# A fourth pair of projection chunks as a 7-product duo, with the attention beside it moved earlier and its result laid out later

## The chip, the cores and the metric

The kernel runs on one core of one Trainium2 chip. The metric is the device time of one execution in microseconds. Before the change it is 2509.84 us, the median of three runs (2509.01 to 2510.19).

## What is computed

256 tokens of width 2048 pass through two transformer blocks in float32. The first has a state-space and a sparse-attention mixer and a gated feed-forward layer. The second is the one that the change touches:

```
h = rms_norm(x, norm_mix_pre)
a_q, a_f, a_i, a_g, b_q, b_k, b_v, b_f, g_a, g_b = split(h @ w_in)
y_a = hgrn2_mixer(a_q, a_f, a_i, a_g, lb, norm_w) @ w_up_a
y_b = fox_mixer(b_q, b_k, b_v, b_f + b_fox_f) @ w_up_b
merged = sigmoid(g_a) * y_a + sigmoid(g_b) * y_b
x = x + rms_norm(merged @ w_o, norm_mix_post)
x = x + rms_norm((silu(gate) * up) @ w_ffn_down, norm_ffn_post)   # of rms_norm(x, norm_ffn_pre)
```

`fox_mixer` is causal attention whose logits carry the running sum of the log of forget gates b_f; `hgrn2_mixer` is a gated linear recurrence. g_a and g_b are 2048 columns wide each, so four chunks of 512 columns each.

## The kernel before

**Units and items.** `plan` lists the work of TensorE as *items* (one chunk of 512 weight columns, as "2ga0") made of *units*: 890 tiles of weights of 512 KB, two K-chunks of 128 by 512 columns each. A plain chunk over K = 2048 is 8 units. The second block's items around the change are, with their first unit: 2bk1 473, 2bv0 481, 2bv1 489, the thin 2bf 497 (8 columns of forget gates), 2ga0 498, 2ga1 506, 2ga2 514, 2ga3 522, 2gb0 530, 2gb2 546, then 2ua0 to 2ua3 at 562, 566, 570 and 574 (up projection of the recurrence's result), 2ub0 to 2ub3 (that of the attention's) and 2o0 to 2o3.

**One unit.** Each float32 operand is split in a rounded high part and a low rest. A product is three matmuls: x low by w high, x high by w high, x high by w low (`three`, line 695). A plain unit is 12 matmuls. SP loads a raw tile (`raw`, 5 buffers), ScalarE rounds it into `whi`, VectorE subtracts into `wlo` (4 slots). ScalarE and VectorE run up to three units ahead of TensorE; each engine's program is a fixed list, written by a generator of its own that walks the items (`walk`) and between units takes one step of a side generator (`side`, `running`): recurrence (`hgrn`), attention (`fox`), layout of results (`o_tiles`, `blocks_o`), operand sums.

**Duos.** Two chunks with the same operand can be one item of 16 units, a *duo*. Before, the mixer of the second block has three: 2ai0, 2gb0 and 2gb2 (`MIXED`, line 18); the feed-forward layers have more. In three of the eight pairs of K-chunks (`SEVEN`) a 2 by 2 block product is formed with 7 products instead of 8: 21 matmuls instead of 24. For it VectorE and ScalarE make sums of blocks of x once (`operand_sums`, line 2319: sums on VectorE, rounding on ScalarE, low part on VectorE, one round for each of the three pairs), sums of weights in each such pair, and corrections when the duo's last matmul is done (`corrected`, `gated`). The sums of x are shared by 2gb0 and 2gb2, and their VectorE part is made during 2ga3; it waits until TensorE is done with the eighth unit before the duo.

**PSUM.** There are eight banks. An item takes four, two or one, and a list `place` gives its first bank; a duo uses the four from `place` for results and the other four for the seven products. The rule is this (lines 521 to 526):

```
if it["kind"] == "duo" or nm[1:3] == "fd" and nm[5] == "0" or nm == "2ua0":
    b0 = 0 if b0 >= 4 else 4
else:
    b0 = 0 if nm[1:] == "fd2_1" or nm in ("2ag0", "2ua1") else b0 ^ 2
```

Before, that gives 2gb0 4, 2gb2 0, 2ua0 4, 2ua1 0, 2ua2 2.

**Results laid out.** The results of recurrence (chunks o0, o1) and attention (o2, o3) must be transposed to feed the up items. Blocks of 32 go through memory: SP writes a chunk to `blocks` (line 3091) and reads it back (line 3098, four reads), VectorE does one `STREAM_TRANSPOSE` of 1024 columns for it (line 2465), and 16 tiles are then split into high and low parts by ScalarE and VectorE (`o_tiles`). SP's list holds these four trips at fixed places between weight loads; o2 and o3 stand five units before 2gb2 and at its start, as units of loads, which are issued ahead of their use.

Of the kernel before, what the change touches and what calls it, by code (L numbers as in the profile page):

```python
# [16 lines left out]
DOWN = [3, 5]  # L17
MIXED = ["ai0", "gb0", "gb2"]
NRAW = 5
# [27 lines left out]
def plan(ins):  # L47
# [59 lines left out]
    for n, nm in enumerate(names):  # L107
        if nm in MIXED:
            duo("2" + nm, [ins["w_in2"][n + a] for a in range(2)], SEVEN, "x")
            continue  # L110
        if names[n - 1] in MIXED:
            continue
        chunk("2" + nm, ins["w_in2"][n], "feat" if nm[:2] in ("af", "aq", "bq", "bk") else "tok")
        if nm == "bv1":
            item("2bf", ins["w_n2"], "thin", [list(range(KT))], 8)
# [63 lines left out]
def build(nc, ins, out):  # L179
# [13 lines left out]
    with ctx:  # L193
# [251 lines left out]
        for n in range(4):  # L445
            chunks[f"o{n}"] = (len(chunks), end["2bf"] + 8 + 8 * n if n < 2 else first["2gb2"] + (-5, 0)[n - 2], (s_oa, 2) if n < 2 else (s_fin, 8),
                               scr[:, :, n * 512:n * 512 + 512])
# [48 lines left out]
        def thin_slot(it):  # L496

            n = it["nc"]
            w = spare[:, 0, 1:3, :].rearrange("p a b -> p (a b)") if n == 64 else hhi[:, 0, :]
            w = w.rearrange("p (k n) -> p k n", k=KT)  # L500
            return w[:, :, 0:n], w[:, :, n:2 * n], w
# [25 lines left out]
        def with_sums(nm):  # L527

            if nm[2:] in ("u0", "u4", "u8") or nm in ("2aq1", "2ga3"):
                return items[[it["name"] for it in items].index(nm) + 1]  # L530
# [8 lines left out]
        def sums_of_x(it):  # L539

            if in_mixer(it):
                return it["name"][2] if it["name"][2] == "i" else "g"
            return it["op"]
# [63 lines left out]
        def tensor(e):  # L607
# [631 lines left out]
            def fox():  # L1239
                while done[0] < end["2bf"] + 6:  # L1240
                    yield
                on.wait_ge(*ev["2bv1"])
                on.wait_ge(*ev["2bk1"])
# [80 lines left out]
            walk(["2aq0", "2aq1", "2ai0"])  # L1324
            side = hgrn()
            walk(["2ag0", "2ag1", "2bq0", "2bq1", "2bk0", "2bk1", "2bv0", "2bv1", "2bf"], side)
            side = chain(side, fox())
            walk(["2ga0", "2ga1", "2ga2"], side)
            assert next(side, side) is side
            walk(["2ga3", "2gb0", "2gb2"])  # L1330
            walk([f"2u{x}{c}" for x in "ab" for c in range(4)])
# [6 lines left out]
        def scalar(e):  # L1338
# [174 lines left out]
            def gate(it):  # L1513

                if in_mixer(it):
                    n = int(it["name"][3])
                    for c in range(2):
                        on.wait_ge(s_cc, 2 * it["dg"] + c + 1)
                        for tb in range(2):
                            o = ai[:, tb, c * 512:c * 512 + 512] if it["name"] == "2ai0" else gab[1][:, n + c, tb, :]  # L1520
                            m = act(o, o, ACT.Copy if it["name"] == "2ai0" else ACT.Sigmoid, scale=rsB[:, tb:tb + 1])
                    m.then_inc(ev[it["name"]][0], 1)
                    return
                on.wait_ge(s_cc, 2 * it["dg"] + 1)
# [16 lines left out]
            def operand_sums(it):  # L1541

                for j in range(len(it["sevens"])):
                    if it["op"] == "h":
                        yield from later(3 + j)
                    on.wait_ge(s_sf, sums_at(it) + j + 1)
                    act(Sx[sums_of_x(it)][j][:, 0], Sfh if it["op"] == "h" else Sf[int(it["name"][0])][j]).then_inc(s_sxh, 1)
                    yield
                    yield
# [296 lines left out]
            def fox():  # L1846
                while done[0] < end["2bf"] + 6:
                    yield
                on.wait_ge(s_oa, 1)
# [6 lines left out]

            def o_tiles():
                for k in range(0, 16, 2):
                    on.wait_ge(s_bt2, chunks["o1" if k < 8 else f"o{k // 4}"][0] + 1)
# [94 lines left out]
            walk(["2ai0"])  # L1954
            side = hgrn()
            walk(["2ag0", "2ag1", "2bq0", "2bq1", "2bk0", "2bk1", "2bv0", "2bv1", "2bf"], side)
            side = chain(side, fox())
            walk(["2ga0", "2ga1", "2ga2"], side)
            assert next(side, side) is side
            walk(["2ga3"], operand_sums(with_sums("2ga3")))  # L1960
            walk(["2gb0"])
            side = chain(later(3), o_tiles())
            walk(["2gb2", "2ua0"], side)
            assert next(side, side) is side
            walk([f"2u{x}{c}" for x in "ab" for c in range(4)][1:])
            walk(["2o0", "2o1"])
# [6 lines left out]
        def vector(e):  # L1973
# [189 lines left out]
            def after(nm, it, banks):  # L2163
# [63 lines left out]
                elif nm == "2bf":  # L2227
                    running.append(forget_gates())
                    for n in range(2):
                        running.append(blocks_o(n, 14 + 8 * n))  # L2230
                elif kind == "ua":
# [31 lines left out]
            def corrected(it):  # L2263
# [55 lines left out]
            def operand_sums(it):  # L2319

                _, s_l, row = fill_of(it["name"])
                hi_t, lo_t = (hhi, hlo) if it["op"] == "h" else (xhi, xlo)
                on.wait_ge(s_unit, it["first"] - (8 if it["op"] == "x" else KT))
                if it["op"] == "x" and it["name"][0] == "2":
                    on.wait_ge(s_keep, 16 if in_mixer(it) else 48)
                for j, p in enumerate(it["sevens"]):
                    if it["op"] == "h":
                        yield from later(3 + j)
                        on.wait_ge(s_sxl, sums_at(it) + j)
                    af, sf = (Afh, Sfh) if it["op"] == "h" else (Af[int(it["name"][0])][j], Sf[int(it["name"][0])][j])  # L2330
                    on.wait_ge(s_l, row + 2 * p + 2)
                    if it["op"] == "x":
# [703 lines left out]
            walk([f"2u{x}{c}" for x in "ab" for c in range(4)][1:])
            walk([f"2o{c}" for c in range(4)])
# [282 lines left out]
```

## Time and profile before

| | us |
|---|---|
| median of three runs | 2509.84 (2509.01 to 2510.19) |
| the profiled execution | 2507.63 |
| its span in the profile | 2505.8 |
| TensorE busy | 2491.9 (99%) |
| VectorE busy | 2019.2 (81%) |
| ScalarE busy | 1379.7 (55%) |

The durations below are from the one profiled execution, so sums are made against its 2507.63 us. The granted clock of TensorE is full speed (1.00) in every stretch shown.

### The profile page before, as it was taken

The page shows a single profiled execution, that of the slowest core. Times are in us where ns is not written, and L with a number is a line of the kernel's source. Part 1 is how long each engine was busy: PE and PEld are TensorE (multiplying, and loading weights), DVE is VectorE, ACT ScalarE, POOL GpSimd, SP SyncE. Part 2 cuts the span into 40 slices and gives each one's busy share as a digit, 9 for nine tenths or more (in the row PEclk, how much of TensorE's full clock was granted, in tenths as well). Part 3 has the DMA queues.
Part 4 walks back from the last instruction along what each step waited for, and adds up shares of the span by engine and source line. Part 5 has one row for each costly group of instructions (what it writes and reads, how often), then busy time and mean ns, then how long its engine had stood idle before and what let it go on. Part 6 is the DMA issues. An engine that isn't in the chain of part 4 may idle for free.

```text
span 2505.8 us, 33910 instructions
## 1 busy us (share of the span) xinstructions
PE 2491.9 (99%) x13197; PEld 2073.5 (83%) x13197; DVE 2019.2 (81%) x2526; ACT 1379.7 (55%) x1793; POOL 53.7 (2%) x68
## 2 busy tenths in 40 slices
PE   9999999999999999999999999999999999999998
PEld 9878878888888888888888888788878888888887
DVE  6787777998899889777878557866689988998886
ACT  5575645555555555566555455634555555554553
POOL 0161000000000000000000000000000000000000
PEclk9999999999999999999999999999999999999999
DMA  8554557676757675776655556776576766677665
GB/s 307 181 161 123 170 164 237 214 253 202 234 185 252 195 242 179 244 224 203 210 175 168 162 176 198 220 260 212 183 257 201 242 221 215 195 236 226 207 200 188
DMA packets 175855, 521.37 MB, mean 208 GB/s; under 512 B 17296, under 2 KB 50320, under 8 KB 174384
## 3 DMA queue, kind: packets, MB, share of 16 engines
q1 hardware_dynamic: 175552, 519.07, 64.6%
q8 instruction: 104, 1.70, 0.3%
q14 instruction: 55, 0.45, 0.1%
q10 hardware_dynamic: 144, 0.15, 0.0%
HBM read 495.68 MB, written 23.07 MB: 207 GB/s over the span
## 4 chain that ended last, share of the span: by engine, by line
PE 94%; DVE 3%; ACT 1%; issue 1%; DMA 0%; SPq 0%; DVEq 0%; ACTq 0%
PE ps L629 93%; PE ps L633 1%; DVE wlo L1980 1%; DVE h L1980 1%; ACT whi L1345 1%; DVE scr L1980 0%; DVE h L1983 0%; DVE spare L1980 0%; DMA blocks<-scr 0%; DVE scr L1983 0%; ACT L1345 0%; ACT W L1345 0%; DMA raw<-in_gu 0%; DMA raw<-in_w_in 0%; ACT scr L1345 0%
## 5 line engine op out<-in xcount | busy, mean ns | idle before, releaser
L1980 DVE TENSOR_TENSOR wlo<-raw,whi 128x1024 fp32r<-128x1024 f32 x884 | 1026.0, 1173 | 389.4 <-ACT whi L1345 385.2
L1345 ACT ACTIVATE whi<-raw 128x1024 fp32r<-128x1024 f32 x884 | 877.0, 1014 | 568.4 <-PE ps L629 530.4
L629 PE MATMUL ps<-whi,xx 128*128 128x512 f32 x3380 | 1044.7, 390 | 0.0
L629 PEld LDWEIGHTS ps<-whi,xx 128*128 128x128 f32 x3380 | 631.4, 188 | 131.2 <-issue 1.4
L629 PE MATMUL ps<-wlo,xx 128*128 128x512 f32 x1690 | 658.6, 390 | 2.1 <-DVE wlo L1980 2.1
L629 PEld LDWEIGHTS ps<-wlo,xx 128*128 128x128 f32 x1690 | 317.1, 188 | 70.8 <-DVE wlo L1980 4.9
L629 PE MATMUL ps<-whi,hhi 128*128 128x512 f32 (+1 forms) x862 | 333.3, 387 | 0.0
L629 PE MATMUL ps<-wlo,hhi 128*128 128x512 f32 (+1 forms) x859 | 332.6, 387 | 0.4 <-DVE wlo L1980 0.4
L629 PE MATMUL ps<-whi,hlo 128*128 128x512 f32 (+1 forms) x856 | 332.8, 389 | 0.1
L629 PE MATMUL ps<-xx,whi 128*128 128x512 f32 (+1 forms) x1088 | 310.8, 372 | 0.0
L629 PEld LDWEIGHTS ps<-xx,wlo 128*128 128x128 f32 x960 | 180.4, 188 | 36.9
L629 PE MATMUL ps<-xx,wlo 128*128 128x256 f32 x960 | 199.1, 279 | 0.0
L629 PEld LDWEIGHTS ps<-wlo,hhi 128*128 128x128 f32 x859 | 161.3, 188 | 33.8 <-DVE wlo L1980 0.8
L629 PEld LDWEIGHTS ps<-whi,hhi 128*128 128x128 f32 x862 | 161.9, 188 | 32.6
L629 PEld LDWEIGHTS ps<-whi,hlo 128*128 128x128 f32 x856 | 160.7, 188 | 33.5 <-PE ps L629 0.5
L629 PEld LDWEIGHTS ps<-xx,whi 128*128 128x128 f32 x1088 | 166.4, 189 | 3.1 <-issue 2.0
L1345 ACT ACTIVATE spare<-h 128x1024 fp32r<-128x1024 f32 (+1 forms) x77 | 78.7, 1030 | 116.8 <-DVE h L1980 102.3
L1345 ACT ACTIVATE spare<-scr 128x1024 fp32r<-128x1024 f32 (+1 forms) x75 | 77.6, 1041 | 110.7 <-DVE scr L1980 97.8
L629 PE MATMUL ps<-spare 128*128 128x512 f32 (+2 forms) x520 | 130.4, 390 | 0.3 <-DVE spare L1980 0.3
L629 PEld LDWEIGHTS ps<-spare 128*128 128x128 f32 x520 | 97.4, 188 | 21.2 <-DVE spare L1980 1.6
L1980 DVE TENSOR_TENSOR spare<-h,spare 128x1024 fp32r<-128x1024 f32 (+1 forms) x77 | 88.2, 1184 | 0.5 <-ACT spare L1345 0.4
L1980 DVE TENSOR_TENSOR spare<-scr,spare 128x1024 fp32r<-128x1024 f32 (+1 forms) x75 | 86.8, 1198 | 0.5 <-ACT spare L1345 0.4
(237 smaller groups left out, 2005.7 us busy)
## 6 DMA issues: line engine op xcount, KB each, us to landing
raw<-in_gu SPq DMA_DIRECT2D x352, 512.0 KB, 4.3
raw<-in_w_in SPq DMA_DIRECT2D x256, 512.0 KB, 3.6
raw<-in_dn SPq DMA_DIRECT2D x176, 512.0 KB, 4.2
raw<-in_w_out SPq DMA_DIRECT2D x32, 512.0 KB, 3.6
W<-blocks SPq DMA_DIRECT2D x128, 128.0 KB, 3.8
raw<-in_w_up SPq DMA_DIRECT2D x32, 512.0 KB, 4.5
raw<-in_w_o SPq DMA_DIRECT2D x32, 512.0 KB, 4.2
blocks<-h SPq DMA_DIRECT2D x16, 512.0 KB, 5.1
```

Source lines behind the costliest of these rows:

```text
L629: return e.matmul(o, l, r, start=start, stop=stop, skip_group_check=skip)
L633: return e.transpose(o, i, C("ident")[0:k, 0:k])
L1345: return e.activation(o, i, f, **kw)
L1980: return e.tensor_tensor(o, a, b, op)
```

## The change

Four things change, all in the second block.

1. 2ga2 and 2ga3 become one duo, 2ga2, of 16 units (514 to 529) with seven products in three of its eight pairs. The sums of x, now shared by 2ga2, 2gb0 and 2gb2, are made after the attention has ended and lie in a part of `h` (`Afm`, `Sfm`); VectorE starts them when TensorE is done with the fourth unit before the duo.
2. 2bf stands before 2bv0 and 2bv1 (unit 481), and `fox` follows `hgrn` without a gate of its own; only its products with the values wait for 2bv1. The first matmul of the attention's scores moves from unit 507 to 499, the last of its values from 517 to 509.
3. The trips of o2 and o3 through memory move from 5 units before and 0 units behind the first of 2gb2 to 11 and 16 units behind it (SP's loads are ahead of TensorE, so their transposes on VectorE now stand in 2ua1 and 2ua2). Eight of the 16 tiles stay in 2gb2, eight go to 2ua0 to 2ua2. o0 and o1 leave one unit later in SP's list, and their transposes stand in the splits of 2ga2.
4. The thin weights of 2bf use another third of `hhi`, and the packing of the weights follows.

The diff, cut to its core:

```diff
-MIXED = ["ai0", "gb0", "gb2"]
+MIXED = ["ai0", "ga2", "gb0", "gb2"]
...
-        if nm == "bv1":
+        if nm == "bk1":
             item("2bf", ins["w_n2"], "thin", [list(range(KT))], 8)
...
+        Afm = two(h[:, 1, 0:512])
+        Sfm = [h[:, 1, 512 + 512 * j:1024 + 512 * j].rearrange("p (s t) -> p s t", s=4) for j in range(len(SEVEN))]
...
-            chunks[f"o{n}"] = (len(chunks), end["2bf"] + 8 + 8 * n if n < 2 else first["2gb2"] + (-5, 0)[n - 2], (s_oa, 2) if n < 2 else (s_fin, 8),
+            chunks[f"o{n}"] = (len(chunks), end["2bv1"] + 9 + 8 * n if n < 2 else first["2gb2"] + (11, 16)[n - 2], (s_oa, 2) if n < 2 else (s_fin, 8),
...
             def fox():
-                while done[0] < end["2bf"] + 6:
-                    yield
-                on.wait_ge(*ev["2bv1"])
                 on.wait_ge(*ev["2bk1"])
...
                 def values(j, po, pt):
+                    on.wait_ge(*ev["2bv1"])
...
-            def o_tiles():
-                for k in range(0, 16, 2):
+            def o_tiles(a, z):
+                for k in range(a, z, 2):
...
-                on.wait_ge(s_unit, it["first"] - (8 if it["op"] == "x" else KT))
+                on.wait_ge(s_unit, it["first"] - (4 if in_mixer(it) else 8 if it["op"] == "x" else KT))
...
+                    if in_mixer(it):
+                        af, sf = Afm, Sfm[j]
...
-            side = hgrn()
-            walk(["2ag0", "2ag1", "2bq0", "2bq1", "2bk0", "2bk1", "2bv0", "2bv1", "2bf"], side)
-            side = chain(side, fox())
+            side = chain(hgrn(), fox())
+            walk(["2ag0", "2ag1", "2bq0", "2bq1", "2bk0", "2bk1", "2bf", "2bv0", "2bv1"], side)
+            side = chain(side, operand_sums(with_sums("2ga1")))
             walk(["2ga0", "2ga1", "2ga2"], side)
             assert next(side, side) is side
-            walk(["2ga3"], operand_sums(with_sums("2ga3")))
-            running.append(chain(blocks_o(2, 17), blocks_o(3, 5)))
+            running.append(chain(blocks_o(2, 33), blocks_o(3, 5)))
             walk(["2gb0"])
-            side = chain(later(3), o_tiles())
-            walk(["2gb2", "2ua0"], side)
+            walk(["2gb2"], chain(later(3), o_tiles(0, 8)))
+            side = chain(later(3), o_tiles(8, 16))
+            walk(["2ua0", "2ua1", "2ua2"], side)
```

**Where the sums of x stand on VectorE.** Before, the third sum and what follows up to the first seven-product pair of 2gb0 (`h<-xx` opens a sum of x, `wlo` is a split of weights, `tlow` or `spare` the low part of a sum; `s_x_sums_hi` and `s_hi` are ScalarE's):

```order
L1980 TENSOR_TENSOR h<-xx 128x512
L1983 SCALAR_TENSOR_TENSOR h<-h 128x128 [waits s_dve_own]
L1980 TENSOR_TENSOR h<-h 128x128
L1983 SCALAR_TENSOR_TENSOR h<-h 128x128 [waits s_dve_own]
L1980 TENSOR_TENSOR h<-h 128x128 [waits s_dve_own]
L1980 TENSOR_TENSOR wlo<-raw,whi 128x1024 [waits s_hi]
L1980 TENSOR_TENSOR tlow<-h,tlow 128x512 [waits s_x_sums,s_x_sums_hi]
L1980 TENSOR_TENSOR h<-raw 128x1024 [waits s_w_sums_lo,s_raw3,s_raw2]
L1980 TENSOR_TENSOR wlo<-raw,whi 128x1024 [waits s_hi] x2
```

After, the third sum stands behind the weight sums and splits of the duo's first seven-product pair, and right before the split of its fifth unit (u4):

```order
L1981 TENSOR_TENSOR h<-raw,h 128x512 [waits s_w_sums] x2
L1981 TENSOR_TENSOR wlo<-raw,whi 128x512 [waits s_hi]
L1981 TENSOR_TENSOR tlow<-h,xsum 128x1024 [waits s_w_sums_hi]
L1981 TENSOR_TENSOR tlow<-h,xsum 128x1024 [waits s_w_sums,s_w_sums_hi]
L1981 TENSOR_TENSOR h<-xx 128x512
L1984 SCALAR_TENSOR_TENSOR h<-h 128x128 [waits s_dve_own]
L1981 TENSOR_TENSOR h<-h 128x128
L1984 SCALAR_TENSOR_TENSOR h<-h 128x128 [waits s_dve_own]
L1981 TENSOR_TENSOR h<-h 128x128 [waits s_dve_own]
L1981 TENSOR_TENSOR wlo<-raw,whi 128x1024 [waits s_hi]
```

What moved: the last sum, which stood ahead of the whole first pair with seven products, now stands behind it.

**Where 2ua1 begins on TensorE.** Before (the last matmuls of 2ua0 and the first of 2ua1):

```order
L629 MATMUL ps<-wlo,xx 128x512
L629 MATMUL ps<-whi,xx 128x512 x2
L629 MATMUL ps<-wlo,xx 128x512
L629 MATMUL ps<-whi,xx 128x512 [waits s_hi,s_corrected]
L629 MATMUL ps<-whi,xx 128x512
L629 MATMUL ps<-wlo,xx 128x512 [waits s_lo]
```

After:

```order
L635 MATMUL ps<-wlo,xx 128x512
L635 MATMUL ps<-whi,xx 128x512 x2
L635 MATMUL ps<-wlo,xx 128x512
L635 MATMUL ps<-whi,xx 128x512 [waits s_hi,s_ev_dve]
L635 MATMUL ps<-whi,xx 128x512
L635 MATMUL ps<-wlo,xx 128x512 [waits s_lo]
```

What moved: the rule of `place` now gives 2ga2 4, 2gb0 0, 2gb2 4, 2ua0 0 and 2ua1 0, so 2ua1's first matmul waits for the VectorE multiply that reads 2ua0's banks (`s_ev_dve`) instead of the corrections of 2gb2 (`s_corrected`).

**What stands before that multiply on VectorE.** Before (`xx<-W,xx` is a tile of `o_tiles`, `W<-W,ps` the multiplies of 2ua0):

```order
L1980 TENSOR_TENSOR xx<-W,xx 128x256 [waits s_xhi]
L1980 TENSOR_TENSOR xx<-W,xx 128x256
L1980 TENSOR_TENSOR wlo<-raw,whi 128x1024 [waits s_hi] x2
L1980 TENSOR_TENSOR W<-W,ps 128x512 [waits s_ev_act,s_unit]
L1980 TENSOR_TENSOR W<-W,ps 128x512
```

After:

```order
L2468 STREAM_TRANSPOSE W<-W 128x1024 [waits s_blocks_read]
L1981 TENSOR_TENSOR wlo<-raw,whi 128x1024 [waits s_hi] x2
L1981 TENSOR_TENSOR xx<-W,xx 128x256 [waits s_xhi]
L1981 TENSOR_TENSOR xx<-W,xx 128x256
L1981 TENSOR_TENSOR W<-W,ps 128x512 [waits s_ev_act,s_unit]
L1981 TENSOR_TENSOR W<-W,ps 128x512
```

What moved: a transpose of a result chunk stands ahead of the two splits, and two tiles between the splits and the multiplies.

## Rows read from the trace of the kernel before

**Rows 1.** The page: busy time by engine; the chain that ended last.

```profile
PE 2491.9 (99%) x13197; PEld 2073.5 (83%) x13197; DVE 2019.2 (81%) x2526; ACT 1379.7 (55%) x1793; POOL 53.7 (2%) x68
...
PE 94%; DVE 3%; ACT 1%; issue 1%; DMA 0%; SPq 0%; DVEq 0%; ACTq 0%
```

**Rows 2.** TensorE's waits: line, releaser, us in total, times, longest.

```profile
PE ps L629 <- DVE wlo L1980: 3.0, 5, 1.0
```

**Rows 3.** Windows (2ga3, 2gb0, 2gb2, two feed-forward duos): busy us by engine, PEclk, DMA.

```profile
1533.41:1574.89 41.48, 41.48 (x185) 34.35 (x184) 36.87 (x38) 22.80 (x25) 0.00 (x0) 1.00 0.76 241
1574.89:1619.20 44.31, 42.55 (x185) 34.03 (x183) 40.88 (x50) 28.68 (x41) 0.00 (x0) 1.00 0.65 209
1886.00:1927.50 41.50, 41.50 (x185) 34.36 (x184) 39.64 (x44) 23.60 (x26) 0.00 (x0) 1.00 0.72 229
1511.65:1533.41 21.76, 21.76 (x98) 18.02 (x97) 14.17 (x25) 10.75 (x13) 0.00 (x0) 1.00 0.48 147
...
1842.94:1886.18 43.24, 42.59 (x184) 33.96 (x184) 40.92 (x45) 23.84 (x26) 0.00 (x0) 1.00 0.74 232
```

**Rows 4.** TensorE's timeline: start, us, operation, idle time before and its releaser.

```profile
1533.41 0.62 PE L629 MATMUL ps<-whi,xx 128*128 128x512 f32 x2
...
1534.09 0.62 PE L629 MATMUL ps<-whi,xx 128*128 128x512 f32 x2
...
1599.80 0.50 PE L629 MATMUL ps<-wlo,xx 128*128 128x512 f32 x1 [1.02 <-DVE wlo L1980]
...
1604.78 0.50 PE L629 MATMUL ps<-wlo,tlow 128*128 128x512 f32 x1 [0.57 <-DVE wlo L1980]
...
1629.85 0.39 PE L629 MATMUL ps<-wlo,xx 128*128 128x512 f32 x1
1630.08 0.62 PE L629 MATMUL ps<-whi,xx 128*128 128x512 f32 x2
```

**Rows 5.** SP's timeline in 2gb2 (DMAs issued: write of o3, reads back, weights).

```profile
1584.99 0.43 SPq L3091 DMA_DIRECT2D blocks<-scr  x1
1588.02 0.33 SPq L3068 DMA_DIRECT2D raw<-in_w_in  x1
1590.31 1.81 SPq L3098 DMA_DIRECT2D W<-blocks  x4
1592.22 12.31 SPq L3068 DMA_DIRECT2D raw<-in_w_in  x5
```

**Rows 6.** VectorE's timeline: sum of x before 2gb0, its first pair; a transpose.

```profile
1527.78 0.69 DVE L1980 TENSOR_TENSOR h<-xx 128x512 f32<-128x512 f32 x1
...
1531.17 1.23 DVE L1980 TENSOR_TENSOR wlo<-raw,whi 128x1024 fp32r<-128x1024 f32 x1 [1.65 <-ACT whi L1345]
1532.31 0.69 DVE L1980 TENSOR_TENSOR tlow<-h,tlow 128x512 fp32r<-128x512 f32 x1
1532.91 1.22 DVE L1980 TENSOR_TENSOR h<-raw 128x1024 f32<-128x1024 f32 x1
...
1536.32 1.42 DVE L1980 TENSOR_TENSOR h<-raw,h 128x512 f32<-128x512 f32 x2
...
1538.25 2.35 DVE L1980 TENSOR_TENSOR tlow<-h,xsum 128x1024 fp32r<-128x1024 f32 x2
...
1599.66 1.24 DVE L2465 STREAM_TRANSPOSE W<-W 128x1024 f32<-128x1024 f32 x1
```

**Rows 7.** ScalarE's timeline: the rounding behind that sum, and the next units' rounding.

```profile
1529.55 0.63 ACT L1345 ACTIVATE tlow<-h 128x512 fp32r<-128x512 f32 x1 [3.74 <-DVE h L1980]
1530.09 2.94 ACT L1345 ACTIVATE whi<-raw 128x1024 fp32r<-128x1024 f32 x3
```

**Rows 8.** VectorE's timeline at the end of 2ua0: two tiles, the two multiplies.

```profile
1626.25 0.76 DVE L1980 TENSOR_TENSOR xx<-W,xx 128x256 fp32r<-128x256 f32 x2
...
1630.28 1.29 DVE L1980 TENSOR_TENSOR W<-W,ps 128x512 f32<-128x512 f32 x2 [0.34 <-PE ps L629]
```

**Rows 9.** VectorE's timeline: the last read of the attention's banks.

```profile
1499.84 0.69 DVE L1980 TENSOR_TENSOR scr<-ps,sm 128x512 f32<-128x512 f32 x1
```

More of the change, by code:

```diff
@@ L498, in thin_slot @@
             n = it["nc"]
-            w = spare[:, 0, 1:3, :].rearrange("p a b -> p (a b)") if n == 64 else hhi[:, 0, :]
+            w = spare[:, 0, 1:3, :].rearrange("p a b -> p (a b)") if n == 64 else hhi[:, 2, :]
             w = w.rearrange("p (k n) -> p k n", k=KT)
@@ L527, in with_sums @@
         def with_sums(nm):
-            if nm[2:] in ("u0", "u4", "u8") or nm in ("2aq1", "2ga3"):
+            if nm[2:] in ("u0", "u4", "u8") or nm in ("2aq1", "2ga1"):
                 return items[[it["name"] for it in items].index(nm) + 1]
@@ L541, in sums_of_x @@
             if in_mixer(it):
-                return it["name"][2] if it["name"][2] == "i" else "g"
+                return "i" if it["name"][2] == "i" else "g"
             return it["op"]
@@ L554, in sums_at, with mixed_to @@
             return sums_from[it["name"][0], sums_of_x(it), it["name"][3] if it["op"] == "h" else ""]
+        def mixed_to(it, n):
+            return ai[:, :, n * 512:n * 512 + 512] if it["name"] == "2ai0" else gab[it["name"][2] == "b"][:, n, :, :]
         def t_parts(it, v):
@@ L1324, in tensor @@
             walk(["2aq0", "2aq1", "2ai0"])
-            side = hgrn()
-            walk(["2ag0", "2ag1", "2bq0", "2bq1", "2bk0", "2bk1", "2bv0", "2bv1", "2bf"], side)
-            side = chain(side, fox())
-            walk(["2ga0", "2ga1", "2ga2"], side)
+            side = chain(hgrn(), fox())
+            walk(["2ag0", "2ag1", "2bq0", "2bq1", "2bk0", "2bk1", "2bf", "2bv0", "2bv1"], side)
+            walk(["2ga0", "2ga1"], side)
             assert next(side, side) is side
-            walk(["2ga3", "2gb0", "2gb2"])
+            walk(["2ga2", "2gb0", "2gb2"])
             walk([f"2u{x}{c}" for x in "ab" for c in range(4)])
@@ L1519, in gate @@
                         for tb in range(2):
-                            o = ai[:, tb, c * 512:c * 512 + 512] if it["name"] == "2ai0" else gab[1][:, n + c, tb, :]
+                            o = mixed_to(it, n + c)[:, tb, :]
                             m = act(o, o, ACT.Copy if it["name"] == "2ai0" else ACT.Sigmoid, scale=rsB[:, tb:tb + 1])
@@ L1546, in operand_sums @@
                     on.wait_ge(s_sf, sums_at(it) + j + 1)
-                    act(Sx[sums_of_x(it)][j][:, 0], Sfh if it["op"] == "h" else Sf[int(it["name"][0])][j]).then_inc(s_sxh, 1)
+                    act(Sx[sums_of_x(it)][j][:, 0], Sfh if it["op"] == "h" else Sfm[j] if in_mixer(it) else Sf[int(it["name"][0])][j]).then_inc(s_sxh, 1)
                     yield
@@ L1846, in fox @@
             def fox():
-                while done[0] < end["2bf"] + 6:
-                    yield
                 on.wait_ge(s_oa, 1)
@@ L1954, in scalar @@
             walk(["2ai0"])
-            side = hgrn()
-            walk(["2ag0", "2ag1", "2bq0", "2bq1", "2bk0", "2bk1", "2bv0", "2bv1", "2bf"], side)
-            side = chain(side, fox())
+            side = chain(hgrn(), fox())
+            walk(["2ag0", "2ag1", "2bq0", "2bq1", "2bk0", "2bk1", "2bf", "2bv0", "2bv1"], side)
+            side = chain(side, operand_sums(with_sums("2ga1")))
             walk(["2ga0", "2ga1", "2ga2"], side)
             assert next(side, side) is side
-            walk(["2ga3"], operand_sums(with_sums("2ga3")))
             walk(["2gb0"])
-            side = chain(later(3), o_tiles())
-            walk(["2gb2", "2ua0"], side)
+            walk(["2gb2"], chain(later(3), o_tiles(0, 8)))
+            side = chain(later(3), o_tiles(8, 16))
+            walk(["2ua0", "2ua1", "2ua2"], side)
             assert next(side, side) is side
-            walk([f"2u{x}{c}" for x in "ab" for c in range(4)][1:])
+            walk([f"2u{x}{c}" for x in "ab" for c in range(4)][3:])
             walk(["2o0", "2o1"])
@@ L2228, in after @@
                     running.append(forget_gates())
+                elif nm == "2bv1":
                     for n in range(2):
-                        running.append(blocks_o(n, 14 + 8 * n))
+                        running.append(blocks_o(n, 15 + 8 * n))
                 elif kind == "ua":
@@ L2280, in corrected @@
                     for c, corr in enumerate((gt, hb)):
-                        o = ai[:, :, c * 512:c * 512 + 512] if it["name"] == "2ai0" else gab[1][:, n + c, :, :]
-                        tt(o, ps[:, b0 + 2 * c:b0 + 2 * c + 2, :], corr, ADD).then_inc(s_cc, 1)
+                        tt(mixed_to(it, n + c), ps[:, b0 + 2 * c:b0 + 2 * c + 2, :], corr, ADD).then_inc(s_cc, 1)
                     return
@@ L2910, in fox @@
             def fox():
-                while done[0] < end["2bf"] + 6:
-                    yield
                 k = [4]
@@ L2941, in fox, with o_tiles @@
                 yield from attend("a2", [(128 * (t[0] + 1), t[2]) for t in T2], N1, 1.0, foxw[0:2], fin)
-            def o_tiles():
-                for k in range(0, 16, 2):
+            def o_tiles(a, z):
+                for k in range(a, z, 2):
                     tiles["x"] += 2
@@ L3024, in vector @@
             walk(["2ai0"])
-            side = hgrn()
-            walk(["2ag0", "2ag1", "2bq0", "2bq1", "2bk0", "2bk1", "2bv0", "2bv1", "2bf"], side)
-            side = chain(side, fox())
+            side = chain(hgrn(), fox())
+            walk(["2ag0", "2ag1", "2bq0", "2bq1", "2bk0", "2bk1", "2bf", "2bv0", "2bv1"], side)
+            side = chain(side, operand_sums(with_sums("2ga1")))
             walk(["2ga0", "2ga1", "2ga2"], side)
             assert next(side, side) is side
-            walk(["2ga3"], operand_sums(with_sums("2ga3")))
-            running.append(chain(blocks_o(2, 17), blocks_o(3, 5)))
+            running.append(chain(blocks_o(2, 33), blocks_o(3, 5)))
             walk(["2gb0"])
-            side = chain(later(3), o_tiles())
-            walk(["2gb2", "2ua0"], side)
+            walk(["2gb2"], chain(later(3), o_tiles(0, 8)))
+            side = chain(later(3), o_tiles(8, 16))
+            walk(["2ua0", "2ua1", "2ua2"], side)
             assert next(side, side) is side
-            walk([f"2u{x}{c}" for x in "ab" for c in range(4)][1:])
+            walk([f"2u{x}{c}" for x in "ab" for c in range(4)][3:])
             walk([f"2o{c}" for c in range(4)])
@@ L3305 @@
         "dn1": second_first(pack(by_blocks(a["w_down"][0], range(NCH - 1)), 4), np.s_[:, :2 * GROUPS[1][1]]),
-        "w_in2": by_halves(second_first(pack(by_blocks(w2p, range(3)), 22), [4, 5, 18, 19, 20, 21]), W2, "2"),
+        "w_in2": by_halves(second_first(pack(by_blocks(w2p, range(3)), 22), [4, 5, 16, 17, 18, 19, 20, 21]), W2, "2"),
         "w_n2": narrow(bf),
```

## The prediction

> **What bounds the kernel now.** I read the page first: TensorE is busy 99% of the span and holds 94% of the chain that ended last [rows 1]. So an edit is worth what it takes from TensorE's matmuls or waits, and a wait on another engine counts only where TensorE ends up behind it. The list of TensorE's waits is short; its largest entry, weight low parts from VectorE, has 5 waits and 3.0 us in all [rows 2]. Then I cut the affected stretch by item. A plain item, 2ga3, takes 21.76 us, and 96 product matmuls in 21.76 us are 0.2267 us each; the duo 2gb0 takes 41.48 with TensorE busy throughout. The duo 2gb2, with the same matmuls, takes 44.31, of which TensorE is busy 42.55, and VectorE has 40.88 us of work there against 36.87 in 2gb0 [rows 3]. Last I read the timelines of the engines inside those windows.
>
> **Matmuls removed: -2.04 us.** 2ga2 and 2ga3 become one duo with three pairs at seven products: 9 of 192 matmuls go. Three matmuls pass in 0.68 us (starts 1533.41 and 1534.09 [rows 4]), so 9 are 9 x 0.2267 = 2.04 us. That agrees with 2 x 21.76 - 41.48 = 2.04 [rows 3]. TensorE is never waiting there, so all of it counts.
>
> **The fox result leaves 2gb2: -2.83 us.** 2gb2 is 44.31 - 41.48 = 2.83 longer than 2gb0 [rows 3]. The stalls stand on weight low parts: 1.02 us before the matmul at 1599.80, 0.57 at 1604.78 [rows 4]. They begin on SP: it issues o3's write at 1584.99, can issue the read back only at 1590.31, and between them starts one weight load and the next only at 1592.22 [rows 5]. ScalarE and VectorE then get their weights late, and a 1.24 us transpose of o2 or o3 [rows 6] pushes the next split back. Both writes, both reads and their transposes now stand in 2ua1 and 2ua2, 16 units later. There an item is plain: a unit of 12 matmuls lasts 2.72 us against 1.2 of VectorE and 1.0 of ScalarE, so an SP hole of the same length (1592.22 - 1584.99, less the two loads that pass) meets five raw buffers and three units of lead. I cost it at nothing there; if that cover is gone, it costs what it costs now, 2.83 (rival C). The eight tiles of o0 and o1 stay in 2gb2, as did as many before; a plain VectorE load of 36.87 plus eight tiles of 0.38 stays near the 39.64 that another duo, from 1886.00, carries without a stall [rows 3].
>
> **Operand sums now run right in front of the duo: +2.1 us.** Before, they were made during 2ga3, four units and more ahead of 2gb0. Now they wait until TensorE has finished the fourth unit of 2ga1, since they borrow the space of h that fox has just left, and they sit between VectorE's weight splits. One sum is a chain: VectorE 1527.78 to 1529.53 (1.75), ScalarE's rounding 0.63, then VectorE's low part, 0.69 long and 0.60 to the next [rows 6, 7]. It stands between two splits (1.14 to 1.23 each), and ScalarE's rounding stands ahead of the next unit's rounding (1.0). With T = 0 at the end of that fourth unit, and by these rows: low split of 2ga1's last unit done 2.35; sum A 4.1; ScalarE's two steps 5.7; low split u0 6.85; low part of A 7.45; first weight sum (1.22, pitch 1.14) 8.6; split u1 9.7; sum B 11.45; the transpose of o0 beside ScalarE's two steps 13.05; split u2 14.25; low part of B 14.85; two half sums of weights (1.42 for both) and the half split of u3 16.8; the two splits of summed weights (2.35, next free 2.27) 19.05; sum C 20.8; ScalarE 0.63 + 1.0 22.4; split u4 23.65. TensorE, unstalled, ends 2ga1 at 4 x 2.72 = 10.88, runs 24 and then 21 matmuls (5.44 + 4.76), begins u4 at 21.08 and wants its low part two matmuls later, 21.53. So it waits 23.65 - 21.53 = 2.1. The bounds are 0 (2gb0, whose sums came early) and 1.76 to 3.5: the nearest case in this trace, the duo from 1842.94 whose sums also stand right before it, takes 43.24, 1.76 above 41.48 [rows 3]; twice that is my upper end. I take the chain's 2.1, next to the 1.76.
>
> **o1's way through memory inside 2ga2: +0.7 us.** o0 and o1 leave one item later, so o1's write, read and transpose fall on the middle of the new duo. The same trip in 2gb2 was 5.3 us of SP (1584.99 to 1590.31) and 1.24 of VectorE [rows 5, 6]. VectorE is behind already; I take half of a transpose, between 0 and 1.4 (one transpose and a little SP).
>
> **Two items on one pair of banks: +1.7 us.** A duo uses all eight PSUM banks and shifts the half at which the next item starts. With three duos in place of two, 2ua0 lands on banks 0 and 1, and 2ua1 is fixed to 0. So 2ua1's first matmul no longer waits for an old correction but for VectorE's two multiplies that read 2ua0. Before, the two items stood on different banks and followed each other without a gap (1629.85, 1630.08 [rows 4]). After 2ua0's last matmul at t, VectorE ends a split at about t - 0.3, does two 0.38 tiles that now stand in front (0.76 for both), then the multiplies (1.29 for both [rows 8]): t + 1.55, and TensorE would have gone on at t - 0.16 by the profile's overlap. That is 1.7. The bounds: 1.3 (multiplies alone) and 2.9 (a transpose of 1.24 in front as well); this wait has no cover, because TensorE has no other bank in its order.
> The Trainium skill ("Perfetto Trace Analysis", section "Matmuls") says that independent matmul groups should rotate through different PSUM banks, so that evacuation of one lies beside the matmuls of the next. By it this change gives up the overlap at one place, and by the rows of 2ua0 and 2ua1 the trace agrees: apart they had no gap. With the rule kept, the sum would be 1.7 lower.
>
> **Fox earlier: 0.** Fox's banks are the new duo's second half. Its last read was at 1499.84, 33 us before 2ga3's end; it is done 8 units (21.8) sooner and is needed 16 units (43.5) sooner, which leaves about 11 us [rows 9]. The moves of 2bf, the thin slot and the weight packing exchange equal work: 0, at most +-0.3.
>
> **Sum.** -2.04 - 2.83 + 2.1 + 0.7 + 1.7 = -0.4. The profiled execution took 2507.63 us for a span of 2505.8; it becomes 2507.2. It stands 2.2 under the median 2509.84 of the three runs shown (2509.01 to 2510.19), so I forecast 2509.5 for a median. 0.2% is 5.0 us, about what a measurement of this kernel can tell from no change.
>
> **Rivals.**
> A, the sums are covered: VectorE gets through them before TensorE needs u4, as in 2gb0, because the lead of three splits and 2ga1's light load absorb them. For it: 2ga3 left VectorE 21.76 - 14.17 = 7.6 us idle with the sums in it [rows 3]. Against: fewer units lie between sums and duo, and 1842.94 paid. Price: -2.04 - 2.83 + 1.7 = -3.2, 2506.7; if the bank wait is hidden too, -4.9, 2505.0, just inside 0.2%.
> B, slower: a VectorE that enters 2ga2 late cannot repay inside it and stays late through all three duos, so each pays like 2gb2 (2.83) instead of one. It decides from the point where VectorE's first split of 2gb0 ends after TensorE wants it. -2.04 - 2.83 + 3 x 2.83 + 1.7 = +5.3, 2515.2. Against: 2gb0 leaves VectorE 41.48 - 36.87 = 4.6 us to catch up, 2gb2 after its stalls 3.4 [rows 3].
> C, the change doesn't free 2gb2: its stall comes from o1's or o0's tiles, which stay, or a hole like SP's costs the same in the up items. Then 2.83 stays paid: +2.4, 2512.3. For it: 2gb2's ScalarE and VectorE have more work than any other duo. Against: the stalls begin behind SP's hole, when weights arrive late.
> The Trainium skill ("DMA: Bandwidth & Descriptors", section "Anatomy of one DMA - SWDGE (gpsimd) path") says that DMA engines do not wait on semaphores; the issuing sequencer does, before it dispatches. By that rule SP's hole moves with the trip, and every load behind it waits; SP's rows from 1584.99 agree, and only whether the up items cover it is in doubt. With the cover the sum is -0.4, without it +2.4.
>
> **Chances and range.** Forecast 0.58, A 0.20, B 0.10, C 0.12. With terms three to five all at their lower ends (0, 0, 1.3) the forecast's case gives -3.6, 2506.3, and all at their upper ends (3.5, 1.4, 2.9) +2.9, 2512.8. A reaches 2505.0 and C 2512.3, with half a microsecond of spread on either side; leaving out B and the tail of A gives 2505.8 to 2513.3. Faster by over 0.2% needs more than A's best case: 0.05. Slower by over 0.2% is B: 0.10. Within 0.2%: 0.85.
>
> **What would show it.** Right: 2ga2 lasts about 44 us, with its stall at the fifth unit on a weight low part whose split stands behind a sum of x; 2gb2 falls to about 41.5; a gap of 1.7 between 2ua0 and 2ua1, ended by a VectorE multiply; SP's hole in 2ua1 with no TensorE gap behind it. 2gb0 over 42 would speak for B, 2gb2 near 44 or stalls in 2ua1 and 2ua2 for C, 2ga2 at 41.5 for A. A stall anywhere before 2ga0, where 2bf moved, would prove the working incomplete.

## The result: 7.5 us slower

The changed kernel takes 2516.2 us in the median of 7 runs (2514.76 to 2517.07), the kernel before 2508.75 in 7 runs beside it. The ratio is 1.003, with a 95% interval of 1.0021 to 1.004: slower, by about 0.3%. The prediction said 2509.5, between 2505.8 and 2513.3, and gave "slower by over 0.2%" a chance of 0.10.

The page of the kernel after, busy time by engine and the chain that ended last, against [rows 1]:

```profile
PE 2495.3 (99%) x13188; PEld 2074.6 (82%) x13188; DVE 2035.0 (81%) x2548; ACT 1381.5 (55%) x1798; POOL 53.8 (2%) x68
...
PE 91%; DVE 5%; issue 2%; ACT 1%; DMA 0%; DVEq 0%; ACTq 0%; SPq 0%
```

Nine matmuls are gone (13197 to 13188), and yet TensorE is busy 3.4 us longer: some matmuls took longer. VectorE's share of the chain rises from 3% to 5%. TensorE's waits in the kernel after (line, releaser, us, times, longest), against [rows 2]:

```profile
PE ps L635 <- ACT whi L1348: 4.9, 2, 3.5
PE ps L635 <- DVE wlo L1981: 3.1, 6, 0.6
PE ps L635 <- DVE W L1981: 1.6, 1, 1.6
```

The first and the third are new. Windows by item of the kernel after: 2aq1, 2ai0, 2ga2, 2gb2, 2ua1 (columns as in [rows 3]):

```profile
1175.45:1192.95 17.50, 13.98 (x65) 11.59 (x66) 12.30 (x24) 7.37 (x10) 0.00 (x0) 0.80 0.35 120
1192.95:1236.33 43.38, 42.72 (x184) 34.17 (x185) 38.92 (x42) 23.65 (x26) 0.00 (x0) 1.00 0.66 218
1498.45:1544.05 45.60, 43.68 (x184) 35.36 (x184) 40.61 (x49) 24.67 (x28) 0.00 (x0) 0.96 0.64 215
1585.53:1627.01 41.48, 41.48 (x184) 34.35 (x184) 37.80 (x44) 26.59 (x35) 0.00 (x0) 1.00 0.62 203
1637.89:1650.73 12.84, 11.23 (x49) 9.30 (x50) 8.51 (x13) 5.47 (x8) 0.00 (x0) 1.00 0.92 331
```

The kernel before, 2aq1 and 2ai0:

```profile
1175.29:1186.44 11.15, 11.15 (x65) 9.73 (x65) 7.76 (x13) 6.50 (x8) 0.00 (x0) 1.00 0.45 138
1186.44:1228.13 41.69, 41.69 (x184) 34.27 (x184) 37.24 (x40) 22.13 (x24) 0.00 (x0) 1.00 0.69 227
```

Item by item this is the account. 2aq1 and 2ai0 take 60.88 us together where they took 52.84: +8.04, in two items that end more than 260 us ahead of the new duo (1236.33 and 1498.45). The new duo and the rest of the moved work make +1.2: 2gb2 is 41.48 (-2.83 against [rows 3]), 9 matmuls less are -2.04, 2ga2 is 45.60 where such a duo without a wait takes 41.48 (+4.12), 2ua1 is 12.84 for 10.88 (+1.96). 8.04 + 1.2 = 9.2, the difference of the two spans (2515.0 and 2505.8); elsewhere the two profiles differ by a few tenths, one way and the other.

What happens at 2aq1 is seen on VectorE. The kernel before and then the kernel after (start, us, operation, idle time before):

```profile
1166.14 1.22 DVE L1980 TENSOR_TENSOR wlo<-raw,whi 128x1024 fp32r<-128x1024 f32 x1
1167.27 0.68 DVE L1980 TENSOR_TENSOR h<-xx 128x512 f32<-128x512 f32 x1
...
1170.66 1.23 DVE L1980 TENSOR_TENSOR wlo<-raw,whi 128x1024 fp32r<-128x1024 f32 x1 [1.65 <-ACT whi L1345]
...
1193.00 2.35 DVE L1980 TENSOR_TENSOR hlo<-h,hlo 128x1024 fp32r<-128x1024 f32 x2
```

```profile
1166.29 1.22 DVE L1981 TENSOR_TENSOR wlo<-raw,whi 128x1024 fp32r<-128x1024 f32 x1
1175.47 0.69 DVE L1981 TENSOR_TENSOR h<-xx 128x512 f32<-128x512 f32 x1 [7.96 <-PE ps L635]
...
1178.86 1.23 DVE L1981 TENSOR_TENSOR wlo<-raw,whi 128x1024 fp32r<-128x1024 f32 x1 [1.64 <-ACT whi L1348]
...
1201.20 2.35 DVE L1981 TENSOR_TENSOR hlo<-h,hlo 128x1024 fp32r<-128x1024 f32 x2
```

ScalarE in the kernel after:

```profile
1177.25 0.63 ACT L1348 ACTIVATE hhi<-h 128x512 fp32r<-128x512 f32 x1 [11.39 <-DVE h L1981]
1177.79 1.99 ACT L1348 ACTIVATE whi<-raw 128x1024 fp32r<-128x1024 f32 x2
```

`h<-xx` opens the first sum of x, here for **2ai0**, the duo of the other mixer. VectorE stands idle 7.96 us before it, until TensorE has finished the unit it waits for. ScalarE's list has the rounding of that sum (`hhi<-h`) ahead of the rounding of 2aq1's first weights (`whi<-raw`), and VectorE's split of them stands behind both, so TensorE, which is waited for, waits in turn. The last line of either VectorE fence (`hlo<-h`) is the low part of the sums of weights in the duo's first pair with seven products: it starts 25.73 us behind the first sum in both kernels, so the whole chain is shifted and not stretched. The line that does it is in the diff: the wait is `it["first"] - (4 if in_mixer(it) else 8 ...)`, and `in_mixer` is true for every duo that is no feed-forward one, 2ai0 among them. The list of changes names this wait for 2ga2's sums alone. TensorE's timeline of the kernel after, at 2aq1, at 2ga2's fifth unit and at 2ua1:

```profile
1178.97 1.19 PE L635 MATMUL ps<-xx,whi 128*128 128x512 f32 x2 [3.54 <-ACT whi L1348]
...
1184.42 0.63 PE L635 MATMUL ps<-xx,whi 128*128 128x512 f32 x2
...
1510.03 0.73 PE L635 MATMUL ps<-whi,xx 128*128 128x512 f32 x2 [1.39 <-ACT whi L1348]
1511.29 0.50 PE L635 MATMUL ps<-wlo,xx 128*128 128x512 f32 x1 [0.53 <-DVE wlo L1981]
...
1512.68 1.06 PE L635 MATMUL ps<-whi,xx 128*128 128x512 f32 x2
...
1639.49 0.74 PE L635 MATMUL ps<-whi,xx 128*128 128x512 f32 x2 [1.62 <-DVE W L1981]
```

Behind the first two waits a pair of matmuls takes 1.06 to 1.19 us, later 0.63 again; behind the third it doesn't. The window behind the first wait shows the granted clock (the number behind POOL):

```profile
1178.97:1184.30 5.33, 5.33 (x16) 4.05 (x16) 4.44 (x8) 1.60 (x3) 0.00 (x0) 0.51 0.42 133
```

For 5.3 us it is 0.51, the lower of its two levels (1.2 of 2.4 GHz), after 3.5 us without a matmul.

### The profile page after: what moved, and what is told of

Same layout as the page of the kernel before. It is cut to its first block, busy times and chain, and to the rows that moved or that the text cites. A ratio compares the mean times of both kernels' runs of the same rounds, so it can differ in the third digit from the quotient of the medians.

```text
span 2515.0 us, 33934 instructions
## 1 busy us (share of the span) xinstructions
PE 2495.3 (99%) x13188; PEld 2074.6 (82%) x13188; DVE 2035.0 (81%) x2548; ACT 1381.5 (55%) x1798; POOL 53.8 (2%) x68
## 4 chain that ended last, share of the span: by engine, by line
PE 91%; DVE 5%; issue 2%; ACT 1%; DMA 0%; DVEq 0%; ACTq 0%; SPq 0%
PE ps L635 90%; DVE wlo L1981 2%; PE ps L639 1%; ACT whi L1348 1%; DVE h L1981 1%; DVE scr L1981 1%; DVE h L1984 1%; DMA raw<-in_gu 0%; DVE spare L1981 0%; DVE W L1981 0%; DVE scr L1984 0%; DVE hlo L1981 0%; ACT L1348 0%; DVE W L1984 0%; ACT scr L1348 0%
```

## Experiments

Theory W: the wait of 2ai0's sums made the kernel slower. Theory C: the clock that fell behind it is a part of the loss of its own. The rivals were that the new duo and a late VectorE cost it (the prediction's rival B), and that the matmuls are slow for another reason.

**e1_ai8: the number put back for 2ai0 alone.**

```diff
-it["first"] - (4 if in_mixer(it) else 8 if it["op"] == "x" else KT)
+it["first"] - (4 if it["name"] == "2ga2" else 8 if it["name"] == "2ai0" else 8 if it["op"] == "x" else KT)
```

> The changed kernel with one number put back: VectorE's sums of x for 2ai0 wait again for the eighth unit before the duo (the change made it the fourth for every duo of the mixer, 2ai0 among them). Theory W (this wait made the kernel slower): 2aq1 falls from 17.50 to 11.15 us and 2ai0 from 43.38 to 41.7, 8.0 us in all, so about 2508.2 against 2508.75 before, ratio 0.998 to 1.000. Rival D (the new duo and the late VectorE in its wake cost it; the time lost at 2aq1 would only be lost further on): 2aq1 gets shorter but a later item longer, the time stays above 2514.

Measured: 2509.05 us, ratio to before 1.0006 (0.9997 to 1.0015). 2aq1, 2ai0 and 2ga2:

```profile
1175.84:1186.99 11.15, 11.15 (x65) 9.73 (x65) 7.76 (x13) 6.49 (x8) 0.00 (x0) 1.00 0.40 138
1186.99:1228.67 41.68, 41.68 (x184) 34.27 (x184) 37.15 (x40) 22.02 (x24) 0.00 (x0) 1.00 0.69 227
1490.61:1536.20 45.59, 43.67 (x184) 35.36 (x184) 40.53 (x49) 24.64 (x28) 0.00 (x0) 0.96 0.64 214
```

The 8.0 us are gone and come back nowhere; 2ga2 is as long as before this edit. Theory W holds, and the rest of the change is no gain. The diff also puts 2ai0's sums into the new part of `h`; this run keeps that, so the place costs nothing.

**e2_only4: the kernel before with that number alone.**

```diff
-it["first"] - (8 if it["op"] == "x" else KT)
+it["first"] - (4 if it["name"] == "2ai0" else 8 if it["op"] == "x" else KT)
```

> The kernel before with that one number alone: the sums of x for 2ai0 wait for the fourth unit before the duo. Nothing else of the change is in it. Theory W: 2aq1 17.5 us, 2ai0 43.4, the kernel 8.0 us slower than before, 2516.8, ratio 1.003. Rival D: under 1 us slower, since there is no new duo.

Measured: 2514.59 us, ratio 1.003 (1.0019 to 1.0041), as for the whole change. 2aq1 and 2ai0:

```profile
1175.66:1192.45 16.79, 13.07 (x64) 10.68 (x64) 12.08 (x23) 6.66 (x9) 0.00 (x0) 0.90 0.39 122
1192.45:1236.54 44.09, 42.84 (x184) 34.32 (x185) 39.15 (x42) 24.37 (x27) 0.00 (x0) 1.00 0.65 216
```

Again 60.88 together, though the clock fell for a shorter time (0.90 over 2aq1, for 0.80). That was the first sign against theory C.

**e3_fill: work for TensorE in the wait.**

```diff
+if it["name"] == "2aq1" and u == 0:
+    for _ in range(15):
+        mm(ps[:, 7, 0:512], xhi[:, 0, 0:128], xx[:, 0, :, :].rearrange("p a b -> p (a b)"))
 on.wait_ge(s_hi, q + 1)
```

> The changed kernel with 15 matmuls of 512 columns put on TensorE in front of the first unit of 2aq1, where it waits 3.54 us; their results go to a PSUM bank that nobody reads. 15 x 0.227 = 3.4 us of work in a wait of 3.54. Theory C (the wait itself cost 3.5 us and the slow matmuls behind it 2.85 more, because TensorE's clock fell while it stood idle): the granted clock stays 1.00 behind the wait, 2aq1 goes from 17.50 to about 14.7, the kernel to about 2513.4. Rival (the matmuls behind the wait are slow for another reason, weights or loads that restart): 2aq1 stays at 17.5.

Measured: 2516.29 us, ratio 1.0036 (1.0022 to 1.005). TensorE's timeline, the added matmuls and what follows:

```profile
1176.78 3.57 PE L635 MATMUL ps<-xx 128*128 128x512 f32 x15
1180.40 0.73 PE L635 MATMUL ps<-xx,whi 128*128 128x512 f32 x2
1181.66 0.50 PE L635 MATMUL ps<-xx,wlo 128*128 128x256 f32 x2 [0.53 <-DVE wlo L1984]
1182.00 0.62 PE L635 MATMUL ps<-xx,whi 128*128 128x512 f32 x2
```

The windows of 2aq1 and 2ai0:

```profile
1176.96:1193.60 16.64, 15.63 (x79) 12.04 (x78) 12.08 (x23) 6.51 (x9) 0.00 (x0) 1.00 0.39 124
1193.60:1237.84 44.24, 42.83 (x184) 34.33 (x185) 39.16 (x42) 24.54 (x27) 0.00 (x0) 1.00 0.66 215
```

Half of theory C holds: with the idle time filled the clock stays 1.00. Its price doesn't: the two items take 60.88 us a third time. TensorE at full speed only meets the later work of ScalarE and VectorE earlier and waits for it (0.53 us above, 0.41 at 1187.92, 0.77 at 1194.35, 0.46 at 1195.52). My number of 14.7 for 2aq1 was wrong, and so was the idea that the clock's part could be won back alone.

**e4_ai5, e9_ai6, e10_ai7: the wait at the fifth, sixth and seventh unit.** The changed kernel, with the number for 2ai0 at 5, 6 and 7.

> The changed kernel with the sums of x for 2ai0 waiting for the fifth unit before the duo: VectorE starts one unit, 2.79 us, earlier, and TensorE's wait of 3.54 becomes 0.75. Theory W with C (a short wait doesn't bring the clock down): 2aq1 11.9 to 12.2 us at clock 1.00, 2ai0 between 41.7 and 43.4, the kernel 5.5 to 7 us under the changed one, 2509.5 to 2511. If any wait there brings the clock down: 2aq1 near 14.7, 2513.

> The changed kernel with the sums of x for 2ai0 waiting for the sixth unit before the duo. 2aq1 and 2ai0 together took 60.88 us with the fourth, 58.10 with the fifth and 52.83 with the eighth. Theory S (one serial chain on VectorE and ScalarE runs from the wait to the duo's fifth unit, so that a unit of 2.79 us earlier gives 2.79 back until it is hidden): 55.3 us. Rival (the loss is the idle time at 2aq1's first unit and its clock, both gone once TensorE doesn't wait there): 52.8 to 53.5.

> The same with the seventh unit before the duo. Theory S: 52.5 by the chain, which is less than TensorE's own 52.6, so 52.8 to 53.0, as with the eighth. Rival: the same 52.8; told apart by the sixth alone.

e4_ai5 took 2513.49 us, ratio 1.0025 (1.0014 to 1.0035); of the other two there is one run each, so only their windows count. 2aq1 and 2ai0 in e4_ai5:

```profile
1175.15:1189.00 13.85, 12.20 (x64) 9.57 (x64) 10.40 (x18) 5.52 (x8) 0.00 (x0) 1.00 0.49 145
1189.00:1233.25 44.25, 42.86 (x184) 34.32 (x185) 39.16 (x42) 24.52 (x27) 0.00 (x0) 1.00 0.67 216
```

In e9_ai6:

```profile
1177.05:1188.20 11.15, 11.14 (x64) 9.51 (x63) 8.24 (x16) 4.07 (x6) 0.00 (x0) 1.00 0.63 183
1188.20:1232.36 44.16, 42.84 (x184) 34.33 (x185) 39.07 (x42) 24.32 (x27) 0.00 (x0) 1.00 0.66 216
```

The sums of the two items are 60.88, 58.10, 55.31 and, with the seventh (e10_ai7, 11.15 and 41.69), 52.84: each unit of 2.79 us earlier gives 2.79 back, until nothing is left (with the seventh VectorE comes straight from the split before, at 1169.73, and doesn't wait at all). e4_ai5 missed its numbers (11.9 to 12.2 for 2aq1); its median is near the 2513 of the other case, but by chance, since that case had the clock fall and here it is 1.00. e9_ai6 met its own: TensorE doesn't wait at 2aq1 any more, yet 2.5 us of the loss are still there, all in 2ai0. So the loss is one serial chain, three rounds of sum, rounding and low part between the splits, from the wait to the duo's first pair with seven products. In e9_ai6 too its last link starts 25.73 us behind the first sum (1171.50 to 1197.23). Where TensorE stands idle on the way, and at which clock, didn't matter here.

**e5_bank: other banks for 2ua0,** on top of e1_ai8.

```diff
-if it["kind"] == "duo" or nm[1:3] == "fd" and nm[5] == "0" or nm == "2ua0":
+if nm == "2ua0":
+    b0 = 2
+elif it["kind"] == "duo" or nm[1:3] == "fd" and nm[5] == "0":
```

> The kernel with 2ai0's wait put back (e1_ai8), and 2ua0 on banks 2 and 3 in place of 0 and 1, so that 2ua0 and 2ua1 no longer share a pair. Theory (2ua1's first matmul waits for VectorE's multiplies of 2ua0 only because of the bank): 2ua1 falls from 12.8 to 10.88 us, the kernel 1.9 under e1_ai8. Rival (VectorE is late there in any case, and 2ua1 or 2ua2 waits for something else of it): 2ua1 and 2ua2 together stay at 23.7.

Measured: 2506.69 us, ratio 0.9998 (0.9989 to 1.0008). 2ua1:

```profile
1629.43:1640.32 10.89, 10.89 (x49) 9.02 (x49) 8.51 (x13) 5.48 (x8) 0.00 (x0) 1.00 0.80 289
```

The wait is gone with the shared bank, and VectorE's work in the window is the same 8.51. The two ratios to the kernel before, 1.0006 for e1_ai8 and 0.9998 here, differ by 2.0 us, but their intervals overlap: it is the window that shows the 1.9.

**e6_late: the third sum of x three units later,** on top of e1_ai8, on VectorE and ScalarE alike.

```diff
+if it["name"] == "2ga2" and j == 2:
+    yield from later(3)
```

> The kernel with 2ai0's wait put back (e1_ai8), and the third sum of x for 2ga2 three units later on VectorE and ScalarE; it is needed only at the duo's twelfth unit. Theory (2ga2's fifth unit waits because the third sum stands before its split): 2ga2 falls from 45.6 to between 41.5 and 42.5, the clock stays 1.00 through it, the kernel 3 to 4 under e1_ai8. Rival (VectorE's work as a whole is too much in 2ga2, whatever its order): the fifth unit gets faster, but the wait turns up at the twelfth or thirteenth, 2ga2 stays over 44.

Measured: 2506.35 us, ratio 0.9993 (0.9984 to 1.0002). 2ga2:

```profile
1493.34:1535.30 41.96, 41.96 (x184) 34.12 (x184) 40.44 (x49) 24.12 (x28) 0.00 (x0) 1.00 0.70 227
```

3.6 us shorter, with the same VectorE work (40.44 for 40.53) in another order. What remains over 41.48 is 0.48. In the medians the intervals of the two runs overlap here too.

**e7_all: the three edits together.**

> All three together: 2ai0's wait put back, 2ua0 on other banks, the third sum of x three units later. If the three are independent: 2ga2 about 42, 2gb0 and 2gb2 41.48, 2ua1 10.88; 1.9 and 3 to 4 under e1_ai8, 4 to 5 under the kernel before, near 2503.3, ratio 0.998. If VectorE's work in one place only moves to the next: over 2506.

Measured: 2503.17 us, ratio 0.9982 (0.9973 to 0.9991): faster than both kernels. 2ga2 and 2gb2:

```profile
1490.33:1532.24 41.91, 41.91 (x184) 34.12 (x184) 40.29 (x49) 24.13 (x28) 0.00 (x0) 1.00 0.71 226
1573.72:1615.20 41.48, 41.48 (x184) 34.36 (x184) 37.81 (x44) 26.62 (x35) 0.00 (x0) 1.00 0.61 203
```

TensorE's waits, of which the first line was 3.0 us in 5 [rows 2]:

```profile
PE ps L637 <- DVE wlo L1985: 1.3, 3, 0.5
```

-2.04 - 2.83 + 0.43 (2ga2 at 41.91 over 41.48) = -4.4 is what is left of the prediction's sum with all three waits removed; the medians differ by 4.3.

**e8_trips: the kernel before with only the trips and half of the tiles moved.**

```diff
-first["2gb2"] + (-5, 0)[n - 2]
+first["2gb2"] + (11, 16)[n - 2]
...
-            side = chain(later(3), o_tiles())
-            walk(["2gb2", "2ua0"], side)
+            walk(["2gb2"], chain(later(3), o_tiles(0, 8)))
+            side = chain(later(3), o_tiles(8, 16))
+            walk(["2ua0", "2ua1", "2ua2"], side)
```

> The kernel before with nothing but the trips of o2 and o3 and half of the tiles moved from 2gb2 to the up items. Theory (2gb2's stall comes from SP's hole and the transposes, and the up items cover both): 2gb2 falls from 44.3 to 41.5, the up items stay at 10.88 each, the kernel 2.8 faster than before, 2504.8. Rival (the hole costs the same in the up items, or 2gb2's own tiles cause the stall): the sum of 2gb2 and the four up items stays at 87.8 to 88.

Measured: 2505.61 us, ratio 0.9993 (0.9984 to 1.0002). 2gb2, and the four items 2ua0 to 2ua3:

```profile
1577.05:1618.53 41.48, 41.48 (x184) 34.35 (x184) 37.81 (x44) 26.62 (x35) 0.00 (x0) 1.00 0.62 203
1618.53:1662.05 43.52, 43.52 (x193) 36.04 (x193) 30.16 (x34) 21.91 (x28) 0.00 (x0) 1.00 0.89 313
```

2gb2 lost its 2.83 us, and the up items are 4 x 10.88 with the trips in them. The saving is shown in the windows; in the median it is at the edge of what the runs can tell.

## Why the prediction was wrong

**The step that failed is the part "Operand sums now run right in front of the duo".** It reads the new wait as one of 2ga2 ("they wait until TensorE has finished the fourth unit of 2ga1") and prices it there alone. The same expression serves 2ai0. A term of +8.04 is missing, and the numbers for the delay stood in the trace before: VectorE opened 2ai0's first sum at 1167.27; 2aq1 is four units long, so the new wait ends where 2aq1 begins, at 1175.29. That is 8.02 us later, and the runs show that the chain has next to no slack: with the sixth unit, 2 x 2.79 earlier, it is 2.44 later, and e9_ai6 lost 55.31 - 52.84 = 2.47. The prediction's last sentence, that a stall anywhere ahead of 2ga0 would prove the working incomplete, is what came true, though it looked for it where 2bf moved.

**The sum without that term.** e1_ai8 is the change without it: +1.15 us by its windows (2ga2 45.59, 2gb2 41.48, 2ua1 12.79), a ratio of 1.0006 (0.9997 to 1.0015) by the medians, where the sum said -0.4.

- Matmuls, -2.04, and 2gb2, -2.83: right, and e8_trips shows the second alone. SP's hole did move with the trip, as the prediction had it. SP's timeline of the kernel after, in the up items, against [rows 5]:

```profile
1633.54 1.53 SPq L3092 DMA_DIRECT2D blocks<-scr  x1
1635.42 0.33 SPq L3069 DMA_DIRECT2D raw<-in_w_up  x1
1639.45 1.81 SPq L3099 DMA_DIRECT2D W<-blocks  x4
```

  From write to read 5.9 us, with one load between (the prediction speaks of two that pass; [rows 5] too shows one, which changes no term), and TensorE loses nothing there.
- The sums in 2ga2, +2.1 at the fifth unit: the chain was right. With T = 1498.45 - 4 x 2.72 = 1487.57 it put the end of u4's split at T + 23.65 = 1511.22. VectorE's timeline of the kernel after, the third sum and that split:

```profile
1506.62 0.68 DVE L1981 TENSOR_TENSOR h<-xx 128x512 f32<-128x512 f32 x1
...
1510.01 1.22 DVE L1981 TENSOR_TENSOR wlo<-raw,whi 128x1024 fp32r<-128x1024 f32 x1 [1.64 <-ACT whi L1348]
```

  It ends at 1511.23. TensorE's idle time is 1.39 + 0.53. What was missing is the clock behind it. The stretch up to the end of the fifth unit in the kernel after, and the same stretch in e4_ai5, where the same idle times left the clock at 1.00:

```profile
1505.93:1515.45 9.52, 7.60 (x25) 5.52 (x25) 7.81 (x12) 5.05 (x6) 0.00 (x0) 0.82 0.47 151
1502.66:1510.60 7.94, 6.02 (x25) 4.36 (x25) 6.23 (x10) 4.80 (x6) 0.00 (x0) 1.00 0.48 155
```

  Of the 4.12 us, 1.58 are thus the clock, and some 2.5 the stall that the sum had as 2.1. e6_late shows the cause of both, the third sum's place.
- o1's trip inside 2ga2, +0.7: 0 in the kernel after. VectorE waits 0.75 us there for a weight tile (at 1521.33, during the trip), but TensorE loses nothing past the fifth unit. In e4_ai5 VectorE's wait is 1.05, and the twelfth and thirteenth unit lose 0.8, so that 2ga2 takes 44.95 (1495.18 to 1540.13) at full clock. What decides whether TensorE loses time there is not shown: e9_ai6, with the clock low at the fifth unit as in the kernel after, loses 0.8 there too.
- The shared banks, +1.7: 1.96, and e5_bank shows that the bank alone makes it. The two tiles and the multiplies stand ahead of it, as the sum had them. VectorE's timeline of the kernel after, against [rows 8]:

```profile
1637.49 0.75 DVE L1981 TENSOR_TENSOR xx<-W,xx 128x256 fp32r<-128x256 f32 x2
1638.16 1.28 DVE L1981 TENSOR_TENSOR W<-W,ps 128x512 f32<-128x512 f32 x2
```

- The attention earlier, 0: from the end of 2bk1 to the end of 2ga3 it is 156.89 us before (1376.69 to 1533.58), and 159.07 after to the end of the new duo (1384.98 to 1544.05), 2.18 more. 4.12 - 2.04 = 2.08 of it are the duo's own; 0.1 is left for the order of 2bf and the attention.

**The rivals.** B named the right sign for a wrong reason, and its 2515.2 is near the 2516.2 measured by luck: 2gb0 (1544.05 to 1585.53) and 2gb2 ran at 41.48, so VectorE's delay doesn't outlast 2ga2. A (covered sums) and C (2gb2 not freed) are both refuted. The range failed with the missing term; without it 2509.05 lies within it. That it is 0.5 from the forecast is luck: the kernel before had a median of 2507.63 beside it, 2.2 under the one that the forecast started from.

## What to carry to other kernels

When a diff changes a wait in a shared helper, list every caller for which the new condition is true and price each at its own place; the trace before tells how long each caller's chain is ahead of its deadline. A wait delays everything that stands behind it in an engine's fixed list, and if that includes work for the engine waited for, and the chain has no slack, a later start comes out at the end one for one (8.02 us later cost 8.04 here, 2.44 later 2.47). Where TensorE's idle time and slow clock lay on such a chain, filling the one and curing the other gave nothing back (e3_fill); starting the chain earlier did (e1_ai8), and in 2ga2 so did moving a link that isn't needed yet behind the deadline (e6_late).

## What the hardware showed that I had not expected

TensorE's granted clock fell to 0.51 for 5.3 us after 3.5 us without a matmul; with 15 matmuls in the 3.5 us (e3_fill) it stayed at 1.00. It also fell to 0.50 in 2ga2, after idle times of 1.39 and 0.53 us, and the 1.62 us ahead of 2ua1 left it at 1.00. The stall in 2ga2 is the same in seven profiles (1.39 to 1.41 and 0.53 us, with the same work ahead of it): behind it the clock is 0.50 in five of them (the kernel after, e1_ai8, e3_fill, e5_bank, e9_ai6) and 1.00 in two (e4_ai5, e10_ai7). So one execution doesn't tell what such a stall costs: the stretch up to the end of the fifth unit took 9.4 to 9.5 us in the five and 7.9 in the two. What decides it stays open.
